# adaLN rounds 2 and 3 scaled and added on GpSimd and summed over partitions by TensorE; the convolution's running sums in two PSUM banks

### Which function is being tuned?

```python
c_act = silu(c)                                   # (1, 1024)
mod = c_act @ w_ada + b_ada                       # w_ada (1024, 6144): 24 MB
sh1, sc1, gt1, sh2, sc2, gt2 = split(mod, 6)
h = rms_norm(x, g_mix) * (1 + sc1) + sh1
z = h @ w_in                                      # 1024 -> 2048: a, g, u, v
y = a * sigmoid(g)                                # GLU, 512 channels
y = causal_depthwise_conv(y, w_dw, 31 taps) + b_dw
y_conv = silu(layer_norm(y, per group of 64))
u, v = gelu(u), layer_norm(gelu(v), per head)
y_sgu = u * (tril(w_s) @ v + b_s)                 # in chunks of 128 tokens
x = x + gt1 * (concat(y_conv, y_sgu) @ w_out)
h = rms_norm(x, g_ffn) * (1 + sc2) + sh2
x = x + gt2 * moe(h)                              # 32 experts, top 1 group, top 2 in it
out = rms_norm(x, g_final)
```

### What was edited?

GpSimd scales each block of rounds 2 and 3 by c (one value for each partition) in place and adds it to the round's first block, kept in its buffer; TensorE then sums the total over the partitions with a stationary of ones, once for each round, behind tiles 10 and 13. The buffers of w_ada follow a table, since the totals keep theirs. The running sums of the convolution lie in PSUM banks 4 and 5; the last tap writes to SBUF. So tiles 8 to 15 of the input projection take turns on two banks instead of four, and some LayerNorm steps and the spreading of the first gate move to other banks and one or two tiles later.

```diff
AHEAD = 4
-    ADA_AFTER = {3: (8, 9), 4: (10, 11), 5: (12, 13), 6: (14, 15), 10: (16, 17), 11: (18, 19), 12: (20, 21), 13: (22, 23)}
+    ADA_BUF = (0, 1, 2, 3, 4, 0, 1, 2, 3, 4, 0, 1, 2, 4, 0, 1, 2, 4, 0, 1, 4, 0, 1, 4)
+    LN_BANK = (2, 5)
     OOB = 2 * S * 2
...
         mod_rows_ready = sem("mod_rows_ready")
-        mod_cols_in = [sem(f"mod_cols_in{r}") for r in range(2)]
+        mod_cols_in = sem("mod_cols_in")
+        ada_summed = sem("ada_summed")
         a1_ready = sem("a1_ready")
...
             def ada_unit(n):
-                b = n % ADA_BUFS
-                old = n - ADA_BUFS
-                if old >= 0:
-                    sp.wait_ge(ada_used, old + 1)
+                b = ADA_BUF[n]
+                if b in ADA_BUF[:n]:
+                    sp.wait_ge(ada_used, n - ADA_BUF[:n][::-1].index(b))
                 r, k = n // KC, n % KC
...
                 sp.dma_start(dst, win_dram[:, :, first:first + CW]).then_inc(win_in[q], 16)
-            for n in range(KC, 2 * KC + ADA_BUFS):
+            for n in range(KC, 2 * KC + 4):
                 ada_unit(n)
...
             sp.dma_start(wout_sb, wout_dram).then_inc(wout_in, 16)
-            for n in range(2 * KC + ADA_BUFS, ROUNDS * KC):
+            for n in range(2 * KC + 4, ROUNDS * KC):
                 ada_unit(n)
...
+            def ada_sum(n):
+
+                k, b = n % KC, ADA_BUF[n]
+                total = ada_buf(ADA_BUF[n - k])
+                pool.wait_ge(ada_in[b], 16 * ADA_BUF[:n + 1].count(b))
+                scaled = pool.tensor_scalar(ada_buf(b), ada_buf(b), c_col[:, k:k + 1], None, ALU.mult)
+                if k == 0:
+                    scaled.then_inc(ada_used, 1)
+                else:
+                    link(scaled)
+                    pool.wait_ge(ada_used, n)
+                    pool.tensor_tensor(total, total, ada_buf(b), ALU.add).then_inc(ada_used, 1)
+
+            pool.wait_ge(c_act_ready, 1)
+            pool.wait_ge(ada_used, KC)
+            for n in range(KC, 2 * KC):
+                ada_sum(n)
             pool.wait_ge(consts_in, 16 * N_CONST)
...
             copied.then_inc(router_packed, 1)
+            for n in range(2 * KC, ROUNDS * KC):
+                ada_sum(n)
...
                     act.dma_start(mod_col[part, v, :], rows[32 * q:32 * q + 1, :].rearrange(
-                        "o (p k) -> o p k", k=KC)).then_inc(mod_cols_in[r - 1], 16)
+                        "o (p k) -> o p k", k=KC)).then_inc(mod_cols_in, 16)
...
                         act.wait_ge(ln_normed, j + 1)
-                    act.activation(ln_sq[:, j, :], ps[:, 5 + j, :], ACT.Square).then_inc(ln_squared, 1)
-                    act.copy(ln_yc[:, j, :], ps[:, 5 + j, :]).then_inc(ln_copied, 1)
+                    bank = LN_BANK[pair] + j
+                    act.activation(ln_sq[:, j, :], ps[:, bank, :], ACT.Square).then_inc(ln_squared, 1)
+                    act.copy(ln_yc[:, j, :], ps[:, bank, :]).then_inc(ln_copied, 1)
...
                 dst = v_sb[:, n - 2 * CT, :] if n < 3 * CT else y_cat[:, n - 2 * CT, :]
-                act.activation(dst, ps[:, n % 4, :], ACT.Gelu_apprx_tanh).then_inc(gelu_ready, 1)
-                if n == 2 * CT + 2:
+                act.activation(dst, ps[:, n % 2, :], ACT.Gelu_apprx_tanh).then_inc(gelu_ready, 1)
+                if n == 2 * CT + 4:
                     mod_cols(1, mod1, [(q, 0) for q in (2, 3)])
-                if 9 <= n < 11:
-                    act.wait_ge(gt1_spread, n - 8)
-                    act.copy(gt1b[:, (n - 9) * HALF:(n - 8) * HALF], ps[:, 7, :]).then_inc(gt1_ready, 1)
+                if 11 <= n < 13:
+                    act.wait_ge(gt1_spread, n - 10)
+                    act.copy(gt1b[:, (n - 11) * HALF:(n - 10) * HALF], ps[:, 7, :]).then_inc(gt1_ready, 1)
                 if 9 <= n < 13:
...
                     ln_squares(0)
-                if n == 12:
+                if n == 13:
                     ln_sqrt(0)
...
-                dve.wait_ge(ada_used, (r + 1) * KC)
+                if r:
+                    dve.wait_ge(ada_summed, r)
+                else:
+                    dve.wait_ge(ada_used, KC)
                 dve.tensor_tensor(rows, ps[:, bank, :], bada_sb[:, r, :], ALU.add).then_inc(mod_rows_ready, 1)
...
                             dve.wait_ge(glu_ready, i + 1)
-                            ins = dve.tensor_scalar(y_cat[:, i, :], y_pad[:, i, 0:S], conv_c[:, i, 0:1],
+                            if i >= 2:
+                                dve.wait_ge(conv_step, tap_at[i - 2])
+                            ins = dve.tensor_scalar(ps[:, 4 + i % 2, :], y_pad[:, i, 0:S], conv_c[:, i, 0:1],
                                                     conv_c[:, i, TAPS:TAPS + 1], ALU.mult, ALU.add)
...
                             dve.wait_ge(conv_step, tap_at[i])
-                            ins = dve.scalar_tensor_tensor(y_cat[:, i, :], y_pad[:, i, k:k + S],
-                                                           conv_c[:, i, k:k + 1], y_cat[:, i, :],
-                                                           ALU.mult, ALU.add)
+                            ins = dve.scalar_tensor_tensor(y_cat[:, i, :] if k == TAPS - 1 else ps[:, 4 + i % 2, :],
+                                                           y_pad[:, i, k:k + S], conv_c[:, i, k:k + 1],
+                                                           ps[:, 4 + i % 2, :], ALU.mult, ALU.add)
                         ins.then_inc(conv_step, 1)
...
                 for i in range(CT):
-                    last = dve.scalar_tensor_tensor(sgu_bias[:, i, :], ps[:, 5, i * P:(i + 1) * P],
+                    last = dve.scalar_tensor_tensor(sgu_bias[:, i, :], ps[:, 6, i * P:(i + 1) * P],
                                                     conv_c[:, i, TAPS + 4:TAPS + 5], sgu_b_row[:, i, :],
...
                 sgu_weights(j)
-            mod_rows(1, mod1, 4)
             conv((2, 3), 0, 5)
...
             v_variance(0)
+            mod_rows(1, mod1, 7)
             conv((2, 3), 10, 14)
...
             ln_norm(0, 0)
-            mod_rows(2, mod2[:], 4)
+            mod_rows(2, mod2[:], 6)
             conv((2, 3), 26, 28)
...
                 ln_norm(1, j)
-            dve.wait_ge(mod_cols_in[0], 32)
-            dve.wait_ge(mod_cols_in[1], 32)
+            dve.wait_ge(mod_cols_in, 64)
             dve.scalar_tensor_tensor(a2_col[:], mod_col[:, 1, :], 1.0, gffn_col[:], ALU.add, ALU.mult
...
-                k = n % KC
-                pe.wait_ge(ada_in[n % ADA_BUFS], 16 * (n // ADA_BUFS + 1))
+                pe.wait_ge(ada_in[ADA_BUF[n]], 16 * ADA_BUF[:n + 1].count(ADA_BUF[n]))
                 for q in range(4):
-                    last = pe.matmul(ps[32 * q:32 * q + 32, bank, :], c_rep[:, k, :],
-                                     ada_buf(n % ADA_BUFS)[:, q * HALF:(q + 1) * HALF],
-                                     start=(k == 0), stop=(k == KC - 1))
+                    last = pe.matmul(ps[32 * q:32 * q + 32, bank, :], c_rep[:, n, :],
+                                     ada_buf(ADA_BUF[n])[:, q * HALF:(q + 1) * HALF],
+                                     start=(n == 0), stop=(n == KC - 1))
                 last.then_inc(ada_used, 1)
+
+            def ada_total(r, bank):
+
+                pe.wait_ge(ada_used, (r + 1) * KC)
+                for q in range(4):
+                    last = pe.matmul(ps[32 * q:32 * q + 32, bank, :], ones[:, 0:32],
+                                     ada_buf(ADA_BUF[r * KC])[:, q * HALF:(q + 1) * HALF], start=True, stop=True)
+                last.then_inc(ada_summed, 1)
...
             def z_tile(n):
-                bank = n % 4
-                if n >= 4:
-                    if n < 2 * CT + 4:
-                        old = n - 4
-                        if old < 2 * CT:
-                            pe.wait_ge(sig_ready if old % 2 else glu_ready, old // 2 + 1)
-                    if n - 4 >= 2 * CT:
-                        pe.wait_ge(gelu_ready, n - 4 - 2 * CT + 1)
+                bank = n % 4 if n < 2 * CT else n % 2
+                if 4 <= n < 2 * CT + 2:
+                    old = n - 4
+                    pe.wait_ge(sig_ready if old % 2 else glu_ready, old // 2 + 1)
+                elif n >= 2 * CT + 2:
+                    pe.wait_ge(gelu_ready, n - 2 - 2 * CT + 1)
                 if n < 2 * CT:
...
                 pe.wait_ge(conv_step, TAPS * CT if pair else TAPS * 2)
-                if not pair:
-                    pe.wait_ge(sgu_bias_ready, 1)
+                if pair:
+                    pe.wait_ge(mod_rows_ready, 3)
+                else:
+                    pe.wait_ge(glu_ready, CT)
+                    pe.wait_ge(sig_ready, CT)
                 for j in range(2):
...
                         pe.wait_ge(ln_copied, j + 1)
-                    pe.matmul(ps[:, 5 + j, :], centre[:], y_cat[:, 2 * pair + j, :], start=True, stop=True
```

(29 more changed lines are left out.)

### What did one profiled run look like?

One profiled execution on the slowest core, in us unless ns is written; L12 is line 12 of the kernel. 1 busy time (PEld: TensorE's weight loads), 2 busy tenths in 40 slices (PEclk: granted clock), 3 DMA queues, 4 the chain that ended last, 5 costly groups with the idle time before them and its releaser, 6 DMA issues. The chain is left out here.

```text
span 561.8 us, 7444 instructions
## 1 busy us (share of the span) xinstructions
PE 460.2 (82%) x2589; PEld 235.7 (42%) x2589; DVE 235.0 (42%) x469; ACT 155.3 (28%) x413; POOL 84.0 (15%) x109
## 2 busy tenths in 40 slices
PE   0859999999999999974689899269999998878800
PEld 0324443443335344653355455135555555445400
DVE  2120998599796425246322222112222222201147
ACT  5121000111400432223443343014443343233013
POOL 7000000000000000020322233102332323121100
PEclk9989999999999999995599899779999999889965
DMA  8999675374209971006279999989999999999365
GB/s 330 420 382 378 268 287 186 144 300 150 76 5 409 416 292 76 37 14 248 56 256 362 364 379 394 394 340 366 363 381 382 376 391 376 380 401 407 124 240 223
DMA packets 39388, 159.71 MB, mean 284 GB/s; under 512 B 7390, under 2 KB 8926, under 8 KB 28062
## 3 DMA queue, kind: packets, MB, share of 16 engines
q1 hardware_dynamic: 30688, 147.60, 68.4%
q0 software_dynamic: 5408, 8.43, 4.7%
q10 hardware_dynamic: 3230, 2.88, 1.5%
HBM read 154.94 MB, written 12.85 MB: 299 GB/s over the span
## 5 line engine op out<-in xcount | busy, mean ns | idle before, releaser
L1374 PE MATMUL ps<-ring,work 128*64 128x256 f32 x1056 | 130.4, 401 | 15.9 <-DMA ring<-in_w_up 10.2
L724 ACT ACTIVATE work<-ps,mod_col,a_col 128x64 f32<-128x64 f32 x264 | 81.4, 417 | 109.4 <-PE ps L1366 109.4
L1374 PEld LDWEIGHTS ps<-ring,work 128*64 128x64 f32 x1056 | 80.3, 144 | 54.0 <-issue 15.2
L1188 PE MATMUL ps<-ring 128*128 128x512 f32 x192 | 87.7, 614 | 2.8 <-DMA ring<-in_w_in 2.8
L821 DVE SCALAR_TENSOR_TENSOR work<-ring,conv_c,work 128x512 f32<-128x512 f32 x120 | 83.4, 746 | 1.2
L1032 DVE TENSOR_TENSOR work<-work,ps 128x128 f32<-128x128 f32 x33 | 9.5, 289 | 153.0 <-ACT work L730 153.0
L1386 PE MATMUL ps<-ring,work 128*64 128x512 f32 x264 | 65.0, 604 | 2.3 <-DVE work L1036 1.2
L1188 PEld LDWEIGHTS ps<-ring 128*128 128x128 f32 x192 | 36.9, 196 | 52.8 <-issue 47.6
L530 POOL DMA_INDIRECT y_rows<-work x32 | 34.4, 1074 | 152.3 <-DVE work L1041 150.0
L1277 PE MATMUL ps<-work 128*128 128x512 f32 x128 | 56.1, 594 | 0.0
L1134 PE MATMUL ps<-ring 128*32 128x512 f32 x192 | 25.2, 634 | 17.6 <-DMA ring<-in_w_ada 17.6
(11 more groups left out here) (178 smaller groups left out, 306.3 us busy)
## 6 DMA issues: line engine op xcount, KB each, us to landing
ring<-in_w_gate SPq DMA_DIRECT2D x32, 1024.0 KB, 18.9
ring<-in_w_up SPq DMA_DIRECT2D x32, 1024.0 KB, 23.2
ring<-in_w_down SPq DMA_DIRECT2D x32, 1024.0 KB, 20.3
ring<-in_w_ada SPq DMA_DIRECT2D x24, 1024.0 KB, 9.6
ring<-in_w_in SPq DMA_DIRECT2D x4, 2048.0 KB, 21.8
work<-in_w_out SPq DMA_DIRECT2D x1, 4096.0 KB, 13.2
ring<-y_rows SPq DMA_DIRECT2D x8, 512.0 KB, 7.2
x_sb<-in_x SPq DMA_DIRECT2D x4, 512.0 KB, 6.9
```

The costliest lines, as they stand in the source:

```text
L724: last = act.activation(dst[:, k, :], ps[:, bank, k * SLOTS:(k + 1) * SLOTS], ACT.Identity, bias=mod_col[:, 0, k:k + 1], scale=a2_col[:, k ...
L1188: last = pe.matmul(ps[:, bank, :], w[:, k, part], h_t[:, k, :], start=(k == 0), stop=(k == KC - 1))
L1374: last = pe.matmul(ps[SLOTS * j:SLOTS * (j + 1), bank, 0:2 * P].rearrange("p (g f) -> p g f", g=2), src[:, k, :], w[:, :, k, j * P:(j + 1) ...
```

### How long did it take before?

| | us |
|---|---|
| median of 3 runs (lowest, highest) | 567.27 (565.52, 567.88) |
| profiled execution, its own time | 563.55 |
| its span | 561.8 |
| TensorE busy | 460.2 |
| VectorE busy | 235.0 |
| ScalarE busy | 155.3 |
| GpSimd busy | 84.0 |

### What did the forecast say?

Both TensorE and VectorE were taken as nearly full from 55 to 180 us. Terms: -3.4 us of slack, +4 for the late reciprocal, +2 for the clock, about +3 us, passed on to the experts: 570 us, range 561 to 588.

### Did it help?

The edit cost 10.2% of the run time.

The changed kernel takes 622.27 us (median of 5 runs, 621.43 to 629.30) against 567.27 us: 55.0 us slower, ratio 1.1017 with a 95% interval of 1.0973 to 1.1061.

What follows compares the result with a forecast made beforehand.

Steps and rivals of the forecast that it cites:

- the price of a scaling on GpSimd: GpSimd's scaling of one block of w_ada by c: 1.9 us for 2048 elements, at about 0.86 ns an element.
- The chain: GpSimd's scalings and adds: about 6.6 us a block with gaps, first block near 55 us, round 3 ending near 155 us.
- the second sum: TensorE, through tile 13 at 146 us, waits some 9 us before it; the LayerNorm variance follows at 157 us.
- the first sum over partitions: TensorE's sum of round 2, near 1 us long; GpSimd's round 2 was to end near 104 us.
- The add: GpSimd's add of a block to the round's total: 4.6 us for 2048 elements, from 454 ns for 128.
- TensorE without the 128 matmuls: adaLN rounds 2 and 3 leave TensorE, 15.4 us in all; VectorE gets the fourth GLU product some 7.5 us sooner.
- The convolution's running sums in PSUM: VectorE's convolution taps: nearly no cost, 752 ns against 746 ns for one operation.
- If GpSimd and VectorE hinder each other: Case for the slow side, during GpSimd's chain: a block takes 8 us and the kernel 588 us.
- The slack: VectorE's 3.4 us between its last tap and the gating products, counted as -3.4 us against the late reciprocal.
- the clock: TensorE's pause before the second sum may lower its clock, so tiles 14 and 15 run slower: +2 us.
- the reciprocal before: VectorE's reciprocal (3342 ns) after the LayerNorm variance: begins at 155 us before the change, 159 us after it.

### Why was the prediction wrong?

The prediction was 570 us (3 us more than before), 561 to 588 us, with slower the likeliest direction (0.46); measured were 622.27 us against 567.27 us before, 55.0 us more. The direction and the path of the loss held; one term of the sum, the price of a scaling on GpSimd, was far off.

- **The main cause, and the term that failed.** GpSimd scales 16 blocks of w_ada (128 x 2048 float32) and makes 14 adds of them, and the second sum over partitions, the LayerNorm variance and two of the input projection's 16 tiles stand behind its last add. The prediction gave the scaling "1.9 us for 2048", from the rate of GpSimd's writing of constants (0.86 ns an element). It takes 5.44 us, 2.66 ns an element: 16 times 3.54 us are 57 us more. The chain was forecast to run from 55 us to 155 us and ran from 59.1 us to 211.6 us: it began 4 us later and took 52 us longer, since the adds and the gaps were a little cheaper than forecast. TensorE waits 34.0 us in front of the second sum, where some 9 us were forecast, and the reciprocal of the LayerNorm behind it begins at 216.1 us instead of 157.1 us. The kernel came out 52 us above the forecast. With the scalings on ScalarE (2.00 us each) and only the adds on GpSimd, TensorE waits 0.9 us and the kernel takes 553.11 us, 2.2% less than before the change (interval 1.6% to 2.7%), where the change as made takes 10.2% more.
- **Waits that the prediction did not have.** It had the first sum over partitions ready near 104 us; it ran at 134.9 us, and TensorE stood 15.1 us for it and 12.2 us more for VectorE. These lie in front of the wait for GpSimd's last add and did not set the time: GpSimd worked on with hardly a gap.
- **Why that estimate was weak.** A memset reads nothing and multiplies nothing, and the trace before had no multiplication by a factor on GpSimd. Having an input is not what costs: two casts in that trace (4 elements in 186 ns, 128 in 289 ns) give 0.8 ns an element, as the memset does. The factor from SBUF is not to blame either: scaled by a constant, a block still took 5.37 us. Why a multiplication takes three times as long as a cast, the runs do not show. The range allowed 8 us for a block; scaling and adding take 10 us.
- **The add**, forecast at 4.6 us from an add of 128 elements in 454 ns, took 4.51 us. The Trainium skill, page GPSIMD Engine Reference, section Elementwise — side-by-side cycle accounting, gives 4497 ns for an add of 2048 float32 elements; the trace agrees with 4513 ns.
- **TensorE without the 128 matmuls.** VectorE was to have the fourth GLU product some 7.5 us sooner; it came 8.3 us sooner (96.2 us against 104.5 us). In the change this lies in front of the long wait and is lost. With the scalings on ScalarE the fourth product comes at 96.0 us too, TensorE waits less than 1 us for any sum, and the kernel ends 12.0 us sooner than the kernel before did beside it (565.09 us).
- **The convolution's running sums in PSUM**, forecast as nearly free, are: 749 ns against 746 ns for a tap, and with them moved but adaLN left on TensorE the kernel takes 0.9996 (0.9973 to 1.0019) of its time before. The prediction missed what they are for. With adaLN on GpSimd and the sums back in SBUF, single taps took up to 4.99 us, the mean 1618 ns, and the kernel 659.04 us in one run.
- **If GpSimd and VectorE hinder each other**, the prediction said, a block takes 8 us. In the change it is VectorE that is held up, and only in the four steps that centre v, with two inputs in SBUF (2772 ns instead of 692 ns), while GpSimd's scalings kept between 5435 and 5459 ns and its adds between 4494 and 4532 ns. It did not set the time.
- **The slack and the clock.** VectorE's 3.4 us of waiting in front of the gating products were used up, as forecast. The pause did lower the clock: the granted clock is 0.50 (1.2 of 2.4 GHz) from 190 to 210 us, in which TensorE did nothing, and the matmuls of the sums took 1058 ns instead of 592 ns. From the start of the second sum to the square root behind it passed 3.7 us, against 2.0 us with the scalings on ScalarE: 1.7 us, where the prediction had 2 us for the clock. From 220 us on the granted clock was 1.00 again. The prediction also set the reciprocal before at 155 us; it began at 157.1 us, since VectorE had taps to run first.
- **A wait that looked costly and was not.** VectorE stood 30.8 us for the rows of the gating biases, behind loads that waited for GpSimd. With these rows loaded first the kernel takes 622.60 us: most of the time moves to the wait for the reciprocal's input, 51.2 us instead of 31.2 us.

What was not tried: the second sum at a later place, behind the output projection. It would show how much of the 57 us of GpSimd's chain can be hidden with the scaling left on GpSimd.

### What carries over to other kernels?

Price an operation by a row of the same operation on the same engine; if there is none, treat its price as the widest term, and take the bound from the dearest row, not from the cheapest: with the 4.6 us of the add for the scaling too, this chain would have been forecast to end near 198 us (estimate: 155 us and 16 times 2.7 us). When work moves to an idle engine, add up that engine's whole chain and set its end against the place in another engine's order that waits for it: here the tile in front of the second sum ends near 145.5 us where nothing holds it up (seen with the scalings on ScalarE), so some 86 us from the first block on were to be had, and 152 us were asked for. Before a long wait is counted as a loss, ask what the waiting engine would meet next.

### What did the runs show of the hardware?

- GpSimd, float32, 128 x 2048: scaling 5.44 us by a factor for each partition, 5.37 us by a constant, adding two blocks 4.51 us. One input is dearer here than two. A cast of int32 to float32 costs 0.8 ns an element (186 ns for 4, 289 ns for 128). ScalarE scales the same block in 2.00 us.
- A VectorE operation with two SBUF inputs that begins while GpSimd works can stand until GpSimd's operation is over (a tap of 0.75 us took 4.87 us), while one whose second input is in PSUM ran at 748 ns next to the same GpSimd work. That agrees with the Trainium skill, page SBUF — State Buffer, section Who interferes with whom, by which an operation with two SBUF inputs contends with a GpSimd operation that reads SBUF, and one with at most one SBUF input does not, outside the modes that use two ports.
- One input in SBUF is no protection by itself: a first tap (one input) with its output in SBUF, begun during a scaling, took 4948 ns; the three begun while GpSimd stood took 532 to 548 ns. With its output in PSUM none took more than 814 ns, though two of the four began beside GpSimd's blocks.
- The first tap, one input and its output in PSUM, took 808 ns; with its output in SBUF 542 ns. For the other taps the place of sum and output made 3 ns.
